# A decoder step on one core: ScalarE's list of the first output product written out, its last jobs reordered, token squares on ScalarE

### What does this kernel compute?

```
h = rms_norm(x, g_pre)
b, c, u, z = split(h @ w_in, 4)              # layer A, 1024 -> 4096
y = b * causal_conv3(c * u)
x = x + rms_norm((y * silu(z)) @ w_out, g_post)
k, v = rope(rms_norm(x, g) @ w_kv)            # three dilation groups
q, z = rope(rms_norm(x, g_pre) @ w_in)        # layer B
o = softmax-weighted sum of 3 dilated window attentions
x = x + rms_norm((o * silu(z)) @ w_out, g_post)
```

### Which lines change?

Four edits.

1. Token squares of pass 0: chunks 2 and 3 are squared by ScalarE (behind the split of weight 1), no longer by VectorE, and the splits on ScalarE behind them come in another order. GpSimd's addition of chunk 3 no longer waits for VectorE's low parts of token block 2 (`s_t[2]`).
2. `dip` holds at the boundary of passes 0 and 1 only (n = 15 and 16), no longer at that of passes 1 and 2 (n = 31 and 32).
3. ScalarE's list of the first output product is written out for all 17 tiles; the other four engines keep their loops.
4. The last jobs: VectorE's `final(13)` moves behind `times_gain(14, 0)` and `gated_lo(15)`; the Newton rounds of job 16 move from GpSimd to VectorE; `final(16)` and its store are cut into two halves of 512 columns.

```diff
         def dip(n, j):
             u = n % UNITS
-            return 2 * (n > 0 and (u == UNITS - 1 and n < TOTAL - 1 and j > 0 or u == 0))
+            return 2 * (n == UNITS - 1 and j > 0 or n == UNITS)
...
             def add_squares(p, c):
                 pool.wait_ge(s_sq, 4 * p + c + 1)
-                if p == 0 and c == 3:
-                    pool.wait_ge(s_t[2], 2)
...
             def square_tokens(p, c):                       # ScalarE
                 kh, k2 = divmod(c, 2)
                 act.wait_ge(s_x[c], 16 * (p + 1))
+                if p == 0:
+                    if c == 3:
+                        act.wait_ge(s_total, 1)
+                    dst = t1[:].rearrange("p k n -> p (k n)").rearrange("p (a n) -> p a n", a=2) if c == 2 else squared
+                    nc.scalar.activation(dst[:] if c == 3 else dst, x[:, kh, 2 * k2:2 * k2 + 2, :],
+                                         ACT.Square).then_inc(s_sq, 1)
+                    return
...
             weight_hi(1)
+            square_tokens(0, 2)
+            scale(2)
+            square_tokens(0, 3)
+            scale(3)
+            for k in range(2):
+                token_hi(0, 2, k)
             weight_hi(2)
             for k in range(2):
-                scale(2 + k)
-                token_hi(0, 2, k)
+                token_hi(0, 6, k)
             weight_hi(3)
-            for k in range(2):
-                token_hi(0, 6, k)
...
-            square_tokens(2)                               # VectorE
             weight_lo(1)
-            square_tokens(3)
...
-        with act.Fori(0, LOOPS) as i:
-            for u in range(2):
-                norms(2 * i + u, u, i)
-        for t in TAIL:
+        for t in range(NT + 1):
             norms(t, t % 2, t // 2, ahead=t + 2 <= NT)
...
         def store_y(j):
+            if j == OUT_JOBS - 1:
+                for half in range(2):
+                    cols = slice(half * BANK, (half + 1) * BANK)
+                    sp.wait_ge(s_y, j + 1 + half)
+                    sp.dma_start(y_prompt[t * P:(t + 1) * P, cols], h_buf[b][:, cols]).then_inc(s_ystore[b], 16)
+                return
...
-        final(IN_LOOP - 1)
         for j in range(IN_LOOP, OUT_JOBS):
             times_gain(j, 0)
             if j + 1 < OUT_JOBS:
                 for x in range(2):
                     gated_lo(j + 1, x)
+            if j == IN_LOOP:
+                final(IN_LOOP - 1)
             times_gain(j, 1)
             rstd_guess(j)
-            final(j)
+            if j + 1 < OUT_JOBS:
+                final(j)
+        newton_steps(dve, nc.vector, OUT_JOBS - 1)
+        for half in range(2):
+            last_half(half)
...
-        for j in range(IN_LOOP - 1, OUT_JOBS):
-            rstd(j)
+        for j in range(IN_LOOP - 1, OUT_JOBS - 1):
+            newton_steps(pool, nc.gpsimd, j)
```

More of the change, by code:

```diff
@@ L751, in square_tokens @@
                 dve.wait_ge(s_x[c], 16)
-                if c == 3:
-                    dve.wait_ge(s_total, 1)
                 src = x[:, kh, 2 * k2:2 * k2 + 2, :]
-                third = t1[:].rearrange("p k n -> p (k n)").rearrange("p (a n) -> p a n", a=2)
-                dst = (scales[0][:], squared[:], third, squared[:])[c]
+                dst = (scales[0][:], squared[:])[c]
                 nc.vector.tensor_tensor(dst, src, src, ALU.mult).then_inc(s_sq, 1)
@@ L2308, in loads_and_stores @@
         for b in range(2):
-            sp.wait_ge(s_ystore[b], 16 * len(range(b, OUT_JOBS, 2)))
+            sp.wait_ge(s_ystore[b], 16 * (len(range(b, OUT_JOBS, 2)) + (b == (OUT_JOBS - 1) % 2)))
     def products(pe):
@@ L2715, in weights_lo, with newton_steps @@
             nc.vector.tensor_tensor(dst, w_raw[n % RAW][:], high, ALU.subtract).then_inc(s_wlo, 1)
+    def newton_steps(engine, unit, j):
+        n = out_height(j)
+        mean, r, e = scratch[0:n, 0:1], stat[0:n, 2:3], scratch[0:n, 1:2]
+        engine.wait_ge(s_guess, 3 * j + 3)
+        for x in range(3):
+            steps = 12 * j + 4 * x
+            if steps > 0:
+                engine.wait_ge(s_newton, steps)
+            unit.tensor_tensor(e, r, r, ALU.mult).then_inc(s_newton, 1)
+            engine.wait_ge(s_newton, steps + 1)
+            unit.tensor_tensor(e, e, mean, ALU.mult).then_inc(s_newton, 1)
+            engine.wait_ge(s_newton, steps + 2)
+            unit.tensor_scalar(e, e, -0.5, 1.5, ALU.mult, ALU.add).then_inc(s_newton, 1)
+            engine.wait_ge(s_newton, steps + 3)
+            unit.tensor_tensor(r, r, e, ALU.mult).then_inc(s_newton, 1)
     def sums_and_lows(dve):
@@ L2865, in final, with last_half @@
                                            in1=h_buf[b][0:n, :], op0=ALU.mult, op1=ALU.add).then_inc(s_y, 1)
+        def last_half(half):
+            j = OUT_JOBS - 1
+            b, cols = j % 2, slice(half * BANK, (half + 1) * BANK)
+            if half == 0:
+                dve.wait_ge(s_h[b], 16 * (j // 2 + 1))
+                dve.wait_ge(s_newton, 12 * j + 12)
+                dve.wait_ge(s_copy, 2 * j + 2)
+            nc.vector.scalar_tensor_tensor(out=h_buf[b][:, cols], in0=out_sb[b][:, cols], scalar=stat[:, 2:3],
+                                           in1=h_buf[b][:, cols], op0=ALU.mult, op1=ALU.add).then_inc(s_y, 1)
         def sample_queries_of(x):
@@ L3025, in weigh_first @@
               .then_inc(s_weigh, 1)
-        def rstd(j):
-            n = out_height(j)
-            mean, r, e = scratch[0:n, 0:1], stat[0:n, 2:3], scratch[0:n, 1:2]
-            pool.wait_ge(s_guess, 3 * j + 3)
-            for x in range(3):
-                steps = 12 * j + 4 * x
-                if steps > 0:
-                    pool.wait_ge(s_newton, steps)
-                nc.gpsimd.tensor_tensor(e, r, r, ALU.mult).then_inc(s_newton, 1)
-                pool.wait_ge(s_newton, steps + 1)
-                nc.gpsimd.tensor_tensor(e, e, mean, ALU.mult).then_inc(s_newton, 1)
-                pool.wait_ge(s_newton, steps + 2)
-                nc.gpsimd.tensor_scalar(e, e, -0.5, 1.5, ALU.mult, ALU.add).then_inc(s_newton, 1)
-                pool.wait_ge(s_newton, steps + 3)
-                nc.gpsimd.tensor_tensor(r, r, e, ALU.mult).then_inc(s_newton, 1)
         pool.wait_ge(s_qrot, q_jobs)
@@ L3064, in low_parts @@
             if i == 1 and out_job(a - 1) is not None:
-                rstd(out_job(a - 1))
+                newton_steps(pool, nc.gpsimd, out_job(a - 1))
             if c in queries_in:
```

### Where does the old version spend its time?

One profiled execution on the slowest core, in us unless ns is written; L12 is line 12 of the kernel. 1 busy time (PEld: TensorE's weight loads), 2 busy tenths in 40 slices (PEclk: granted clock), 3 DMA queues, 4 the chain that ended last, 5 costly groups with the idle time before them and its releaser, 6 DMA issues.

```text
span 2580.3 us, 39983 instructions
## 1 busy us (share of the span) xinstructions
PE 2468.9 (96%) x14168; PEld 2259.7 (88%) x14168; DVE 1532.0 (59%) x2946; ACT 1170.2 (45%) x2671; POOL 894.1 (35%) x824
## 2 busy tenths in 40 slices
PE   6999999999999879999999999999999999899997
PEld 5999999999987667777999999998888899788885
DVE  7999778867734333211454554434665665788884
ACT  5777776766655432100101001003665566666662
POOL 4667566644322201111222222323222222243333
PEclk9999999999999989999999999999999999899999
DMA  5354544444555453872445455456686565544541
GB/s 196 132 177 141 202 166 148 152 164 166 188 176 169 156 169 125 255 215 105 113 101 125 115 112 128 102 142 206 227 285 231 181 206 189 182 144 161 174 144 66
DMA packets 274344, 421.60 MB, mean 163 GB/s; under 512 B 78072, under 2 KB 192528, under 8 KB 267008
## 3 DMA queue, kind: packets, MB, share of 16 engines
q1 hardware_dynamic: 270048, 375.48, 47.1%
q10 hardware_dynamic: 4128, 44.00, 5.2%
HBM read 299.76 MB, written 163.68 MB: 180 GB/s over the span
## 4 chain that ended last, share of the span: by engine, by line
PE 57%; DMA 2%; DVE 2%; ACT 1%; SPq 1%; issue 1%; POOL 0%; ACTq 0%; DVEq 0%; POOLq 0%
PE p_pair L2381 13%; PE p_pair L1662 7%; PE p_pair L1663 7%; PE p_pair L1664 7%; PE p_pair L1626 4%; PE p_pair L1628 4%; PE p_pair L1627 4%; PE p_pair L2371 3%; PE p_tps L2351 2%; PE g_score L2343 1%; PE g_score L2344 1%; PE g_score L2342 1%; PE p_pair L2373 1%; DMA g_kv_raw<-scratch_kv_rows 1%; PE p_tps L2463 1%
## 5 line engine op out<-in xcount | busy, mean ns | idle before, releaser
L531 PE MATMUL a_pair<-a_t_hi,a_w_hi 128*128 128x342 f32 (+1 forms) x1288 | 415.7, 323 | 18.0 <-issue 11.6
L533 PE MATMUL a_pair<-a_t_hi,a_w_lo 128*128 128x342 f32 (+1 forms) x1288 | 415.2, 322 | 0.0
L532 PE MATMUL a_pair<-a_t_lo,a_w_hi 128*128 128x342 f32 (+1 forms) x1288 | 414.4, 322 | 0.0
L1662 PE MATMUL p_pair<-p_ht_hi,p_q_hi 128*128 128x416 f32 (+1 forms) x960 | 335.9, 350 | 0.4 <-DVE p_turned L1796 0.4
L1663 PE MATMUL p_pair<-p_ht_lo,p_q_hi 128*128 128x416 f32 (+1 forms) x960 | 335.7, 350 | 0.0
L1664 PE MATMUL p_pair<-p_ht_hi,p_q_lo 128*128 128x416 f32 (+1 forms) x960 | 334.4, 348 | 0.0
L1855 POOL TENSOR_TENSOR p_q_out<-p_q_out,p_turned 128x416 f32<-128x416 f32 (+1 forms) x120 | 142.1, 1199 | 397.3 <-DVE p_turned L1796 327.4
L531 PEld LDWEIGHTS a_pair<-a_t_hi,a_w_hi 128*128 128x128 f32 x1288 | 245.9, 191 | 21.5 <-issue 21.0
L1794 DVE TENSOR_TENSOR p_q_out<-p_pair,p_table 128x416 f32<-128x416 f32 (+1 forms) x120 | 93.0, 775 | 284.9 <-PE p_pair L1664 147.6
L532 PEld LDWEIGHTS a_pair<-a_t_lo,a_w_hi 128*128 128x128 f32 x1288 | 245.4, 190 | 0.0
L533 PEld LDWEIGHTS a_pair<-a_t_hi,a_w_lo 128*128 128x128 f32 x1288 | 245.0, 190 | 0.0
(11 more groups left out here) (256 smaller groups left out, 6134.7 us busy)
## 6 DMA issues: line engine op xcount, KB each, us to landing
a_w_raw<-a_w_in SPq DMA_DIRECT2D x48, 1024.0 KB, 4.9
out_cache_kv_g_sample<-cache_kv_g ACTq DMA_DIRECT2D x40, 684.0 KB, 4.5
p_table<-rope_columns SPq DMA_DIRECT2D x60, 416.0 KB, 3.2
scratch_q_tiles<-p_q_out SPq DMA_DIRECT2D x48, 512.0 KB, 5.7
g_q_raw<-scratch_q_tiles SPq DMA_DIRECT2D x48, 512.0 KB, 4.8
scratch_partial<-g_parts SPq DMA_DIRECT2D x32, 520.0 KB, 5.3
g_parts<-scratch_partial SPq DMA_DIRECT2D x32, 520.0 KB, 4.9
g_rows_hi<-scratch_ht_tiles SPq DMA_DIRECT2D x29, 512.0 KB, 5.8
```

Of the source, the lines that this page charges most:

```text
L531: nc.tensor.matmul(out, hi[:, k, :], th, start=k == 0, stop=False)
L532: nc.tensor.matmul(out, hi[:, k, :], tl, start=False, stop=False)
L533: last = nc.tensor.matmul(out, lo[:, k, :], th, start=False, stop=k == KH - 1)
L1662: nc.tensor.matmul(out, hi, ht_hi[:, k, cols], start=(k == 0), stop=False)
```

### What were the times without the change?

| | |
|---|---|
| median of 3 runs | 2580.22 us (2577.77 to 2580.47) |
| profiled execution | 2582.08 us, span 2580.3 us |
| PE busy | 2468.9 us (96%) |
| PE weight loads | 2259.7 us (88%) |
| VectorE busy | 1532.0 us (59%) |
| ScalarE busy | 1170.2 us (45%) |
| GpSimd busy | 894.1 us (35%) |
| DMA | 421.60 MB, mean 163 GB/s |

### What happened to the run time?

Run time went down by 0.81%.

The changed kernel takes 2560.06 us (median of 4 runs, 2559.07 to 2563.17) against 2580.34 for the kernel before, run beside it: a ratio of 0.9919 with an interval of 0.9898 to 0.9940. The forecast was 2559.0, the range 2553 to 2570. A second set of six runs on another occasion gave 2558.06, ratio 0.9913 (0.9887 to 0.9939).

What follows compares the result with a forecast made beforehand. TensorE, busy 2468.9 of 2580.3 us, bounds the kernel; gains come only from its idle time and stretches below full clock. Terms -3.3 - 2.0 - 9.9 - 6.3 = -21.5 give 2560.6, set to 2559.0 against the runs' median; range 2553 to 2570.

Steps and rivals of the forecast that it cites:

- Head: First token splits: VectorE done with block 6 at 28.4 instead of 31.69, so TensorE's fourth product starts earlier; -3.3 us.
- Beside an idle GpSimd: Head: VectorE's splits up to block 6 run unstretched, since GpSimd has folded by about 25.
- I pass the whole shift on: Head: VectorE paces the work behind block 6, so its whole shift is kept, -3.3 us; bounds 0 and -5.
- the cover that might go: Head: if ScalarE, carrying 2.7 us more, is late, VectorE's cover is gone and the gain is 0.
- Boundary: Passes 1 and 2: earlier weight splits shorten TensorE's waits, but the clock falls again; -2.0 us, range -3.5 to +3.
- the hand schedule's 3.2: Boundary of passes 1 and 2: going down both engines' lists by hand gives -3.2 us at full clock.
- First output product: One table load in all: TensorE's 8.2 us of waits and tile 15's 1.7 go; -9.9 us, other end -6.
- The slack of 0.4 us a pair: First output product: ScalarE's chain at 21.74 us a pair of tiles lies 0.4 under TensorE's 22.14.
- that rival: First output product: y loads, 0.6 us longer a tile, pace the phase; 2564.6 us, chance 0.15.
- The rival of evacuations behind splits: Boundary of passes 1 and 2: evacuations wait behind the splits, +3 instead of -2; 2564.0 us, chance 0.12.
- the slower rival: First output product: y load takes 8.6 us instead of 5.0, kernel ends at 2601; decides from about 7.2; chance 0.04.
- Last jobs: Kernel's end: earlier product -3.5, faster 24 matmuls -1.3, Newton on VectorE -1.0, halves -0.5; together -6.3 us.

Runs made afterwards that it cites:

- first profile: Profiled execution of the changed kernel in its first set of runs: 2563.17 us, the longest of the four, span 2561.3.
- 1: Kernel before with the first edit alone (squares of token chunks 2 and 3 on ScalarE): 2577.05 us, ratio 0.9992.
- 5: Changed kernel with the table loads of the former loop put back by small exponentials, ScalarE's list still written out: 2573.35 us, ratio 0.9973.
- 7: Changed kernel with the last final and last store whole again, Newton rounds still on VectorE: 2558.17 us, ratio 0.9917.
- 8: Changed kernel with the first group's sample queries and new rows loaded at the start of the attention phase: 2558.05 us, ratio 0.9912.
- 9: Changed kernel with the dip gone at the boundary of passes 0 and 1 too: 2553.12 us, ratio 0.9895.
- 10: Changed kernel with the dip gone at both boundaries and the first group's sample queries loaded early: 2556.03 us, ratio 0.9908.
- 11: The changed kernel unaltered, run and profiled again (its second profile): 2558.06 us, ratio 0.9913.
- 2: Kernel before with the second edit alone (no dip at the boundary of passes 1 and 2): 2578.69 us, ratio 0.9997.
- 3: Kernel before with the third edit alone (ScalarE's list of the first output product written out): 2570.37 us, ratio 0.9967.
- 6: Kernel before with only GpSimd's addition of chunk 3 no longer waiting for VectorE's low parts of token block 2: 2578.81 us, ratio 0.9996.
- 4: Kernel before with the fourth edit alone (last jobs' order, Newton rounds on VectorE, last final and store in halves): 2573.39 us, ratio 0.9975.

### Why was the prediction right, point by point?

The forecast of 2559.0 met 2560.06. The mechanisms were those of the prediction; the head's term was too small, the others were met within what executions differ by, and a loss that it didn't have stood against that in the profiled execution. That the number was met to 1 us is therefore in part luck: against the same profile of before the changed kernel ended 19.0 us earlier in one execution and 24.4 in another.

- **Head, -3.3 predicted.** VectorE done with block 6 at 28.4 predicted, 28.0 measured in an execution that started 0.6 earlier: a gain of 3.1 up to there, so this term was met. "Beside an idle GpSimd" was not quite so, and not by the prediction's own times either, in which the fold ends at about 25, inside block 2's 24.4 to 26.1; the stretch measured 0.6. The step that was wrong is the next one, "I pass the whole shift on". What was left out is the next meeting of VectorE and GpSimd, at 35.35, which the shift moves to a cheaper place: 1.5 us more. The prediction followed VectorE's list to block 6 and took the rest as moved along unchanged. 4.5 to 4.6 is the edit's lead in all eight traces that have it (first profile, kernels 1, 5 and 7 to 11), whether the clock fell in the head or not. ScalarE, named as the cover that might go, is in fact what VectorE waits for (7.1 us), without cost to the end.
- **Boundary, -2.0.** 2.3 to 2.5 measured in the eight traces that have the edit against the profiled execution, about 1.1 against others. Waits stay, and the clock falls behind them in some executions (kernels 2, 5, 7, 10, 11) and not in others (the first profile, 8, 9). The step that was wrong is that this makes a difference for the new order: the gain is 2.3 to 2.4 with the fall and 2.5 without, since VectorE paces TensorE there, and the hand schedule's 3.2 at full clock is not reached at full clock either. For the old order the clock does make a difference, and more than the prediction saw: its window ends at 487, but the mean clock was 0.57 from 486 to 490 as well, and executions with 1.00 there are 1.2 to 1.4 us better. Half of the 2.5 is that one execution's clock. The rival of evacuations behind splits describes what TensorE waits for now, but not the price.
- **First output product, -9.9.** 11.2 and 11.1 measured against the profiled execution, 9.2 and more against others, 9.6 in the median of the edit alone. Why 11.2 and not 9.9 against the same execution was not followed up. The waits went whole, and what tile 15 lost too; the traces with the old loop show that a loss like tile 15's is not there in every execution. The slack of 0.4 us a pair was read too small: the square waits 0.87 to 0.93 us for TensorE in each of the tiles from 735 to 769 us, 1.8 a pair. So the y load isn't in TensorE's way, and it lands in that time, as the argument against that rival said. The y load landed in 5.1 (4.7 before in the phase), far from the 7.2 of the slower rival.
- **Last jobs, -6.3.** 6.2 measured, 6.55 in the median of the edit alone: start 3.6 (3.5 predicted; the prediction's own 2540.51 and 0.85 make 2541.36, which is 3.6), 24 matmuls 1.2 (1.3), Newton 1.0 (1.0), halves 0.45 (0.5). The 24 matmuls took 6.9 to 8.4 us in the five traces with the old order and 5.7 in the eight with the new, so against other executions the edit gives up to 1.5 more. 256 KB landed in 2.1 us, 512 KB in 2.7, and the second half doesn't wait for the first to land. The estimate from the Trainium skill, page "SBUF — State Buffer", section "The DMA setup-cost knee", by which a half takes 2.6 us and the halves cost 1.3, does not hold at this place.
- **The sum.** The measured terms make 24.5 us against the profiled execution of before, 3 us more than predicted. 19.0 came in the profile, since the attention phase lost 6 us in late loads. The changed kernel again didn't lose them, and its span is 24.4 shorter, the sum of the terms. The medians give 20.3 and 23.0, against medians of before that lie 1.0 to 1.7 us below its profiled execution, one that lost much at the boundary. The prediction had no term for these loads, only its range.

### What carries over to other kernels?

Ask of a loop on ScalarE what tables its body needs at its head and at its end: if they differ, each iteration pays the loads, and writing the list out for the one engine removes them while the others keep their loops: here 14 loads, put back, cost 13 us. Where two engines hold each other up, moving the start of one moves the stretch to what stands beside it (5.44 us became 5.71 one pair earlier); that alone gave 2.7 of 4.6 us, and the rest came when work left one of them. A wait should be read in more than one execution: half of what the boundary gained was the clock of one. And a shift on a pacing engine has to be followed until that engine has met the others it shares with once more: here the second meeting was worth a third of the gain.

### What did the runs show of the hardware that was not expected?

- The clock behind the same waits went both ways in one program: 1.00 throughout 468 to 490 us in the first profile, 0.58 for 4 us in the second, with the three first waits alike to 0.1 us. In the kernels with the old boundary the mean clock of 486 to 490 us was 0.57 and 0.52 in two and 1.00 in three (1, 3, 6), behind waits of the same 5.9 us.
- In the head, too, at the third product's first matmul, behind a wait of nearly one length (first profile, then the second):

```profile
25.98 0.40 PE L505 MATMUL a_pair<-a_t_hi,a_w_hi 128*128 128x344 f32 x1 [2.09 <-DVE a_t_lo L789]
```

```profile
27.52 0.62 PE L505 MATMUL a_pair<-a_t_hi,a_w_hi 128*128 128x344 f32 x1 [2.02 <-DVE a_t_lo L789]
```

  The first runs on at full clock, its twelve matmuls in 2.2 us, the second, the same program, takes 3.5 for them. What came before differs: the second execution started 1.5 us later. VectorE pacing both, the edit's lead is 4.6 and 4.5 all the same.
- That start, TensorE's first matmul, lies between 13.66 and 15.29 us in the thirteen traces, whatever the kernel. It follows the landing of the second chunk of tokens: VectorE's square of it starts at 6.68 to 8.31 us, and the first matmul 6.98 to 6.99 behind in every trace. This one landing moves all that follows by up to 1.6 us, and the difference is still there at 160 us.
- An issue on SyncE's queue, 0.3 to 0.8 us in the rows around it, took 2.88 us at 1796.63, about 2 us in kernels 1, 4 and 11, and 0.49 in kernels 2 and 3, where TensorE waits 2.4 us for the load ahead of it all the same: the long issue is not what makes that load late. Issues of 2.5 us and more stand in every trace, in the kernel before one of 4.23 us at 1769.54.
